# Hyena/mLSTM layer: unread matmuls between the filter layers, a new order of the head's loads, size sums on GpSimd

## The chip, the cores and the metric

One Trainium2 chip, 8 cores, one launch. Every core runs the same program; the first stages are computed by all cores alike, the later ones for each core's own strip of the grid. The metric is the device time in microseconds of the slowest core. Engines: PE (TensorE), DVE (VectorE), ACT (ScalarE), POOL (GpSimd), SP (SyncE, which here only issues DMAs).

## The reference

A layer of a hybrid model runs on 128 prompt tokens and 1024 sample tokens: modulated RMS norm, a projection, a Hyena long convolution beside a chunkwise mLSTM, an output projection and a gated convolutional FFN. The change touches the computation of the Hyena filter and its spectrum, and of the first modulation vectors:

```python
z = jnp.concatenate([t, jnp.cos(bands * wpos), -jnp.sin(bands * wpos)], axis=-1)
h = jnp.sin(fr * (z @ w1 + b1))
h = jnp.sin(fr * (h @ w2 + b2))
h = jnp.sin(fr * (h @ w3 + b3))
h = h @ w4
h = h * jnp.concatenate([decay, decay], axis=-1)
hf, hb = h[:, :D_HY], h[:, D_HY:]
k = jnp.concatenate([hf, zeros, hb[:0:-1]], axis=0)
k = k / jnp.sum(jnp.abs(k), axis=0, keepdims=True)
...
mod = jax.nn.silu(c) @ ada_w[l] + ada_b[l]      # six vectors, for the sample and for the prompt
```

The spectrum of k is needed for the convolution, and the sum of the absolute values ("sizes") for its scale.

## The kernel before, in words

The function `filter_and_spectra` is the head of the program, its first 110 us. Each engine has its own instruction list, and semaphores tie the lists together; an engine works its list in order, so what stands behind a waiting instruction waits too. The order on every list is written by hand.

**Loads.** SP issues the head's loads on one queue: filter inputs and layer weights, then the eight modulation parts (`ada`, 1 MB each, a ring of four buffers, so part p waits until part p - 4 is multiplied, `part_done`), and between them the decay tables (three groups of three tiles, 768 KB each), the transform matrices (`forward_raw`), and 13 small loads of parameter rows (`loads`, read with `rows_in`). Behind the parts come the nine loads of the tokens, which wait for `part_done` too, and the next weight units.

**Filter network.** TensorE, ScalarE and VectorE run three layers in two halves each (`mlp_half`, `scale_product`, `mlp_argument`). ScalarE makes the sine of a half and right after it scales the next layer's product of that half. Then come modulation parts 0 and 1 (`ada_part`: four matmuls of 512 columns, recorded as eight passes), and the tile loop.

**Tile loop.** The filter has nine tiles (NT = 9, the last is the prompt's). For tile j TensorE makes the product with the last filter weights (six passes into two banks), VectorE multiplies by the decay (the taps, L2077, into `summed`), ScalarE rounds (`k_hi`, L1968) and takes absolute values (`size`, L1971), GpSimd subtracts the first half of the rounding (`k_lo`, L1752), VectorE takes the larger of the two size halves (`take_size`, L2044) and subtracts the second half (`split_second_half`, L2049). `summed` and `size` have two buffers. TensorE sums the sizes of tile j - 2 over the partitions with a column of ones (`sum_sizes`, L1802, two passes) and does a modulation part (L1794). Behind tile 2 it transposes five blocks of parameter rows; behind tile 7 it transposes the finished modulation group (`turn_group`, L1785), which ScalarE copies out of PSUM (`copy_group`, L1923) ahead of its tile 6. VectorE adds the bias of the modulation at tile 8 (`modulation`).

**Behind the loop.** The size sums are needed before the spectrum is complete: the filter's bias times the sum is added to row 0 of tile 0, and for the prompt to row 0 of tile 8 (`add_bias`, L2098 and L2103; `biased_row_hi` on ScalarE, L1961; `biased_row_lo` on VectorE, L2108). TensorE does spectrum(0), the last size sum, spectrum(1) (which waits for the biased row), spectrum(2), a transpose of the sums, the prompt's spectrum and nine more spectra; ScalarE copies out half of each (L1990) and rounds the next weight unit (L218) once the prompt's spectrum is done, and GpSimd subtracts (L222) and combines.

Of the kernel before, what the change touches and what calls it, by code (L numbers as in the profile page):

```python
# [1524 lines left out]
def filter_buffers(nc):  # L1525

    with Phase(nc, "filt") as m:
# [3 lines left out]
            h_hi=m.sb("h_hi", [P, FW], F32R), h_lo=m.sb("h_lo", [P, FW], F32R), part_rows=m.sb("part_rows", [P, 2, AW]),  # L1531
# [5 lines left out]
def filter_and_spectra(nc, io, mem, dram, buffers, k_hi, k_lo, norm, stage, spec_out):  # L1537
# [8 lines left out]
    with Phase(nc, "kt") as ph:  # L1546
        rows, ada, wide, w4, w4_pm, h, h_hi, h_lo, part_rows, decay, vec, turn_vec, summed, size = (buffers[n] for n in (
            "rows", "ada", "wide", "w4", "w4_pm", "h", "h_hi", "h_lo", "part_rows", "decay", "vec", "turn_vec", "summed", "size"))
        kept, bias_rows = w4_pm[0:1], part_rows[:, 1, :]
# [54 lines left out]
        size_mm = ph.sem("sizes_summed")  # L1604
        sums_copied = ph.sem("sums_copied")
# [31 lines left out]
        PARTS_AT_TILE = {j: j + 1 for j in range(1, PARTS - 1)}  # L1637
        ROWS_AT = 2
# [35 lines left out]
        def _(sp):  # L1674
# [24 lines left out]
            for p in range(PARTS):  # L1699
# [8 lines left out]
                if p == 2:  # L1708
                    sp.wait_ge(zeroed, 1)
                    for dst, src in loads:  # L1710
                        sp.dma_start(dst, src).then_inc(rows_in, 16)
                if p == 3:
                    load_decays(1)
                if p == 4:
                    load_decays(2)
# [22 lines left out]
        def _(pool):  # L1738
# [9 lines left out]
            for i in range(FORWARD_PIECES):  # L1748
                split_forward_lo(nc.gpsimd, 1, slice(UNIT // FORWARD_PIECES * i, UNIT // FORWARD_PIECES * (i + 1)))
            for j in range(NT):  # L1750
                pool.wait_ge(k_hi_done, j + 1)
                nc.gpsimd.tensor_tensor(k_lo[:, 0, j, :], summed[:, j % 2, 0], k_hi[:, 0, j, :].bitcast(F32),  # L1752
                                        ALU.subtract).then_inc(k_lo_done, 1)
            step = Chain(pool, pool_step)
# [11 lines left out]
        def _(pe):  # L1766
            def mlp_half(layer, i):

                if layer:
                    pe.wait_ge(sin_done, 2 * layer - 1 + i)  # L1770
# [27 lines left out]
            def sum_sizes(j):  # L1798

                pe.wait_ge(largest, j + 1)  # L1800
                row = 0 if j < NT - 1 else 32
                nc.tensor.matmul(ps[row:row + 1, SIZE_BANK, :], mem["ones"][:, 0:1], size[:, j % 2, 0, :],  # L1802
                                 start=j in (0, NT - 1), stop=j in (NT - 2, NT - 1)).then_inc(size_mm, 1)
# [6 lines left out]
            def spectrum(g):  # L1810
# [7 lines left out]
                for i in range(2):  # L1818
                    for q in range(2):
                        if g % 3 < 2:  # L1820
                            sine, r, x = kind_of(g), residue(kind_of(g), i, q), kind_of(g)
                        else:
# [3 lines left out]
                                       lambda t, _: k_hi[:, x, 2 * r + t, on], lambda t, _: k_lo[:, x, 2 * r + t, on], range(2))  # L1826
                last.then_inc(full, 1)
# [19 lines left out]
            for i in range(2):  # L1847
                mlp_half(2, i)
            pe.wait_ge(cond_ready, 1)
            for p in range(2):  # L1850
                ada_part(p)
# [3 lines left out]
            for j in range(NT):  # L1855
# [11 lines left out]
                if j == TURN_AT:  # L1867
                    turn_group(0)
                if j >= 2:
                    sum_sizes(j - 2)  # L1870
                if j in PARTS_AT_TILE:
                    ada_part(PARTS_AT_TILE[j])
            pe.wait_ge(tapped, 2 * NT - 2)
            sum_sizes(NT - 2)
# [3 lines left out]
            pe.wait_ge(bias_added, 1)  # L1878
            sum_sizes(NT - 1)
# [3 lines left out]
            spectrum(1)  # L1883
# [24 lines left out]
        def _(act):  # L1908
# [54 lines left out]
            for j in range(NT):  # L1963
                if j == TURN_AT - 1:
# [3 lines left out]
                nc.scalar.activation(k_hi[:, :, j, :], summed[:, j % 2], ACT.Copy).then_inc(k_hi_done, 1)  # L1968
                if j >= 2:
                    act.wait_ge(size_mm, j - 1)  # L1970
                nc.scalar.activation(size[:, j % 2], summed[:, j % 2], ACT.Abs).then_inc(sized, 1)  # L1971

            def copy_sums():
                for i, n in enumerate((NT - 1, NT)):
                    act.wait_ge(size_mm, n)
# [3 lines left out]
            for i in range(2):  # L1979
                biased_row_hi(i)  # L1980
# [29 lines left out]
        def _(dve):  # L2010
# [52 lines left out]
            for j in range(NT):  # L2063
                i, bank = j % 2, 2 * (j % 2)
                if j - 1 == TURN_AT:
                    modulation(0)
# [26 lines left out]
            def add_bias(i):  # L2093
                partition = 32 * i
                row = bias_rows[partition:partition + 1, :]
                dve.wait_ge(size_mm, NT - 1 + i)
# [13 lines left out]
            add_bias(0)  # L2110
            take_size(NT - 1)
            biased_row_lo(0)
# [3 lines left out]
            biased_row_lo(1)  # L2116

# [897 lines left out]
```

## Time and profile before

| | |
|---|---|
| median of 3 runs | 679.62 us (679.24 to 680.23) |
| the profiled execution | 680.26 us |
| its span on the slowest core (core 2) | 678.2 us |
| spans of the eight cores | 670.8 to 678.2 us |
| busy in the span: PE, DVE, ACT, POOL | 627.9, 393.4, 205.8, 156.4 us |

The span runs from the first to the last instruction of a core; the time of an execution holds a little more. In the views, "idle before <- releaser" is how long an engine stood before an instruction, and what ended the wait. PEclk is the granted TensorE clock, as a share of 2.4 GHz, so 0.50 is 1.2 GHz. Matmuls are pipelined: two starts in a row tell more than one duration. A view may merge instructions that follow one another (x8); the DMA view gives the time from issue to landing.

### The profile page before, as it was taken

The page shows a single profiled execution, that of the slowest core. Times are in us where ns is not written, and L with a number is a line of the kernel's source. Part 1 is how long each engine was busy: PE and PEld are TensorE (multiplying, and loading weights), DVE is VectorE, ACT ScalarE, POOL GpSimd, SP SyncE. Part 2 cuts the span into 40 slices and gives each one's busy share as a digit, 9 for nine tenths or more (in the row PEclk, how much of TensorE's full clock was granted, in tenths as well). Part 3 has the DMA queues.
Part 4 walks back from the last instruction along what each step waited for, and adds up shares of the span by engine and source line. Part 5 has one row for each costly group of instructions (what it writes and reads, how often), then busy time and mean ns, then how long its engine had stood idle before and what let it go on. Part 6 is the DMA issues. An engine that isn't in the chain of part 4 may idle for free. (4 is left out here: it accounts for less than half of the span.)

```text
span 678.2 us, 10106 instructions; the slowest of 8 cores (670.8 to 678.2 us)
## 1 busy us (share of the span) xinstructions
PE 627.9 (93%) x4071; PEld 565.0 (83%) x4071; DVE 393.4 (58%) x881; ACT 205.8 (30%) x335; POOL 156.4 (23%) x140
## 2 busy tenths in 40 slices
PE   4597997899999999999999897999999999999995
PEld 1244797776778989999998797999897999999995
DVE  2387547931112442498898744645955888888212
ACT  3356597411212322224212543000123322222001
POOL 2343198722020220240000405345000001101000
PEclk9999798899999999999999999599999999999999
DMA  5999261479780106544337898990325777776740
GB/s 137 318 339 326 66 215 66 173 233 337 233 277 1 62 1 193 155 151 147 118 40 263 261 302 269 325 292 27 124 97 188 227 209 223 208 222 197 238 152 35
DMA packets 74278, 126.25 MB, mean 186 GB/s; under 512 B 5133, under 2 KB 62197, under 8 KB 68599
## 3 DMA queue, kind: packets, MB, share of 16 engines
q1 hardware_dynamic: 73795, 125.56, 58.8%
q8 instruction: 32, 0.52, 0.4%
q14 instruction: 15, 0.12, 0.1%
q10 hardware_dynamic: 436, 0.04, 0.0%
HBM read 110.30 MB, written 15.29 MB: 185 GB/s over the span
## 5 line engine op out<-in xcount | busy, mean ns | idle before, releaser
L2504 PE MATMUL psum<-strip_squares,strip_weights 128*128 128x180 f32 (+1 forms) x896 | 142.4, 321 | 0.9 <-DVE strip_squares L2888 0.8
L2504 PEld LDWEIGHTS psum<-strip_squares,strip_weights 128*128 128x128 f32 x896 | 140.4, 190 | 2.6 <-issue 1.6
L260 PE MATMUL psum<-head_big_hi,w_hi 128*128 128x256 f32 (+3 forms) x386 | 104.2, 337 | 3.2 <-POOL head_big_lo L679 3.2
L2905 DVE SCALAR_TENSOR_TENSOR strip_conv_acc<-psum,par,strip_conv_acc 128x120 f32<-128x120 f32 (+1 forms) x352 | 92.3, 339 | 17.7 <-ACT strip_conv_acc L2734 17.7
L262 PE MATMUL psum<-head_big_lo,w_hi 128*128 128x256 f32 (+3 forms) x386 | 100.8, 328 | 0.0
L264 PE MATMUL psum<-head_big_hi,w_lo 128*128 128x256 f32 (+3 forms) x386 | 100.6, 328 | 0.0
L260 PEld LDWEIGHTS psum<-head_big_hi,w_hi 128*128 128x128 f32 x386 | 67.8, 193 | 16.6 <-issue 12.3
L262 PEld LDWEIGHTS psum<-head_big_lo,w_hi 128*128 128x128 f32 x386 | 67.7, 192 | 4.2
L264 PEld LDWEIGHTS psum<-head_big_hi,w_lo 128*128 128x128 f32 x386 | 67.6, 193 | 4.3
L915 POOL TENSOR_TENSOR w_lo<-w_raw,w_hi 128x2048 fp32r<-128x2048 f32 (+1 forms) x6 | 28.1, 4682 | 103.8 <-ACT w_hi L1121 103.8
L2734 ACT ACTIVATE strip_conv_acc<-psum,par 128x144 f32<-128x144 f32 x44 | 20.7, 471 | 81.9 <-PE psum L2504 81.7
L2489 POOL TENSOR_TENSOR strip_gated<-strip_conv_acc 128x144 f32<-128x144 f32 x22 | 10.3, 489 | 150.7 <-DVE strip_conv_acc L2905 150.7
L2504 PE MATMUL psum<-strip_gated,strip_weights 128*128 128x144 f32 x352 | 43.3, 286 | 0.0
L2504 PEld LDWEIGHTS psum<-strip_gated,strip_weights 128*128 128x128 f32 x352 | 43.2, 190 | 0.0
L260 PE MATMUL psum<-w_hi,head_big_hi 128*128 128x272 f32 (+1 forms) x144 | 41.4, 287 | 0.0
L264 PE MATMUL psum<-w_hi,head_big_lo 128*128 128x272 f32 (+1 forms) x144 | 41.0, 285 | 0.0
L262 PE MATMUL psum<-w_lo,head_big_hi 128*128 128x272 f32 (+1 forms) x144 | 41.0, 285 | 0.0
L1227 ACT ACTIVATE head_stage<-psum,par 128x1154 f32<-128x1154 f32 x8 | 10.5, 1314 | 58.7 <-PE psum L264 58.7
L260 PEld LDWEIGHTS psum<-w_hi,head_big_hi 128*128 128x128 f32 x144 | 27.2, 189 | 0.0
L262 PEld LDWEIGHTS psum<-w_lo,head_big_hi 128*128 128x128 f32 x144 | 27.2, 189 | 0.0
L264 PEld LDWEIGHTS psum<-w_hi,head_big_lo 128*128 128x128 f32 x144 | 27.2, 189 | 0.0
L1477 DVE SCALAR_TENSOR_TENSOR hyx_x<-psum,par,hyx_x 128x1154 f32<-128x1154 f32 x4 | 5.7, 1420 | 36.5 <-ACT hyx_x L1227 36.5
(338 smaller groups left out, 1029.5 us busy)
## 6 DMA issues: line engine op xcount, KB each, us to landing
strip_weights<-ffn_w_up SPq DMA_DIRECT2D x22, 1024.0 KB, 6.2
later_ada<-ada_w SPq DMA_DIRECT2D x16, 1024.0 KB, 9.0
filt_ada<-ada_w SPq DMA_DIRECT2D x8, 1024.0 KB, 13.7
w_raw<-w_in SPq DMA_DIRECT2D x8, 1024.0 KB, 8.5
strip_weights<-ffn_w_down SPq DMA_DIRECT2D x8, 1024.0 KB, 6.3
strip_weights<-w_in SPq DMA_DIRECT2D x6, 1024.0 KB, 12.7
rownorm_x<-x_sample SPq DMA_DIRECT2D x8, 512.0 KB, 10.4
scratch_kt<-kt_spec SPq DMA_DIRECT2D x4, 1024.0 KB, 4.5
```

The source lines that it names most:

```text
L260: ins = nc.tensor.matmul(out, wh, x_hi(k, i), start=begin, stop=False)
L262: ins = nc.tensor.matmul(out, wh, x_lo(k, i), start=False, stop=False)
L264: ins = nc.tensor.matmul(out, wl, x_hi(k, i), start=False, stop=end)
L915: nc.gpsimd.tensor_tensor(weight_part("lo", u), raw(u), weight_part("hi", u).bitcast(F32), ALU.subtract)\
L1227: nc.scalar.activation(target(n), product_at(n), ACT.Identity, scale=w[1], bias=bias).then_inc(center_done, 1)
L1477: stt(out=out, in0=src[:, 0:WT], scalar=w[0], in1=out, op0=ALU.mult, op1=ALU.add).then_inc(tap_done, 1)
L2489: gtt(g[:, n, :], acc[:, (4 * i + 2 + j) % 8, :], acc[:, (4 * i + j) % 8, :], ALU.mult).then_inc(gated, 1)
L2504: ins = nc.tensor.matmul(out, weight_block(u, k, j), x_of(k), start=first and k == 0, stop=last and k == n - 1)
L2734: A(own_grid(acc[:, n % 8, :]), strip_grid(up_bank(n))[:, :, 1:1 + OWN_W], ACT.Identity, scale=tap_weight(i, loc, 4), bias=ffn_bias(i, loc ...
L2905: ins = stt(out=out, in0=strip_grid(up_bank(n))[:, r0 + dy:r1 + dy, 1 + dx:1 + dx + OWN_W], scalar=tap_weight(i, loc, t), in1=out, op0=ALU ...
```

## The change

- TensorE gets matmuls of ones by ones whose result nobody reads (`keep_busy`): 5 and 3 ahead of the two halves of layers 1 and 2, and 8 behind layer 2.
- Modulation part 1 moves from ahead of tile 0 to behind it. The other parts stay where they were.
- On SP's queue decay group 1 moves ahead of part 2; decay group 2 and the small rows move behind part 3. TensorE's five transposes of rows go behind tile 3, VectorE's copies of them into tile 4.
- GpSimd adds up the sizes of tiles 0 to 6 in a new buffer (`size_sum`, `add_sizes`), behind its subtract of the tile after. TensorE sums that buffer once and tiles 7 and 8 by themselves. ScalarE's sizes wait for the addition (`size_added`) instead of TensorE's sum.
- The size sum of tile 8 goes into the middle of spectrum(1). The rounding of the biased row of tile 0 goes ahead of the sizes of tile 8 on ScalarE, and its subtract ahead of the maximum on VectorE.
- The copies of the modulation group go behind tile 6 on ScalarE, their transposes behind tile 8 on TensorE, the modulation itself behind the second biased row on VectorE.

```diff
@@ -1528,7 +1528,7 @@
             w4=m.sb("w4", [P, 2 * DH]), w4_pm=m.sb("w4_pm", [P, 2, DH]), h=m.sb("h", [P, FW]),
-            h_hi=m.sb("h_hi", [P, FW], F32R), h_lo=m.sb("h_lo", [P, FW], F32R), part_rows=m.sb("part_rows", [P, 2, AW]),
+            h_hi=m.sb("h_hi", [P, FW], F32R), h_lo=m.sb("h_lo", [P, FW], F32R), part_rows=m.sb("part_rows", [P, 2, AW]), size_sum=m.sb("size_sum", [P, DH]),
             decay=m.sb("decay", [P, NT, DH]), vec=m.sb("vec", [P, 4]), turn_vec=m.sb("turn_vec", [P, 4]), warm_out=m.sb("warm_out", [P, 8]),
@@ -1546,7 +1546,7 @@
             "rows", "ada", "wide", "w4", "w4_pm", "h", "h_hi", "h_lo", "part_rows", "decay", "vec", "turn_vec", "summed", "size"))
-        kept, bias_rows = w4_pm[0:1], part_rows[:, 1, :]
+        kept, bias_rows, size_sum = w4_pm[0:1], part_rows[:, 1, :], buffers["size_sum"]
         w4_hi, w4_lo = k_hi[:, :, NT - 1, :], k_lo[:, :, NT - 1, :]
@@ -1602,6 +1602,7 @@
         size_mm = ph.sem("sizes_summed")
+        size_added = ph.sem("sizes_added")
         sums_copied = ph.sem("sums_copied")
@@ -1634,8 +1635,8 @@
-        PARTS_AT_TILE = {j: j + 1 for j in range(1, PARTS - 1)}
-        ROWS_AT = 2
+        PARTS_AT_TILE = {j: j + 1 for j in range(PARTS - 1)}
+        ROWS_AT = 3
         FORWARD_PIECES = 4
@@ -1705,14 +1706,13 @@
                     sp.dma_start(forward_raw(1), io["k_fwd"][0]).then_inc(forward_in[1], 16)
-                if p == 2:
+                if p == 1:
+                    load_decays(1)
+                if p == 3:
+                    load_decays(2)
                     sp.wait_ge(zeroed, 1)
...
                         sp.dma_start(dst, src).then_inc(rows_in, 16)
-                if p == 3:
-                    load_decays(1)
-                if p == 4:
-                    load_decays(2)
                 if p == FORWARD_AFTER:
@@ -1747,10 +1747,21 @@
                 split_forward_lo(nc.gpsimd, 1, slice(UNIT // FORWARD_PIECES * i, UNIT // FORWARD_PIECES * (i + 1)))
+            def add_sizes(j):
...
+                pool.wait_ge(largest, j + 1)
+                if j == 0:
+                    nc.gpsimd.tensor_copy(size_sum[:], size[:, 0, 0, :]).then_inc(size_added, 1)
+                    return
+                pool.wait_ge(size_added, j)
+                nc.gpsimd.tensor_tensor(size_sum[:], size_sum[:], size[:, j % 2, 0, :], ALU.add).then_inc(size_added, 1)
...
             for j in range(NT):
...
                                         ALU.subtract).then_inc(k_lo_done, 1)
+                if j and j < NT - 1:
+                    add_sizes(j - 1)
             step = Chain(pool, pool_step)
@@ -1764,9 +1775,15 @@
         def _(pe):
+            def keep_busy(times):
...
+                for _ in range(times):
+                    nc.tensor.matmul(ps[:, 2, 0:P], mem["ones"][:], mem["ones"][:], start=True, stop=True)
...
             def mlp_half(layer, i):
                 if layer:
+                    keep_busy(5 - 2 * i)
                     pe.wait_ge(sin_done, 2 * layer - 1 + i)
@@ -1797,17 +1814,20 @@
-                pe.wait_ge(largest, j + 1)
+                if j < NT - 2:
+                    pe.wait_ge(size_added, NT - 2)
+                else:
+                    pe.wait_ge(largest, j + 1)
                 row = 0 if j < NT - 1 else 32
-                nc.tensor.matmul(ps[row:row + 1, SIZE_BANK, :], mem["ones"][:, 0:1], size[:, j % 2, 0, :],
-                                 start=j in (0, NT - 1), stop=j in (NT - 2, NT - 1)).then_inc(size_mm, 1)
+                nc.tensor.matmul(ps[row:row + 1, SIZE_BANK, :], mem["ones"][:, 0:1], size[:, j % 2, 0, :] if j >= NT - 2 else size_sum[:],
+                                 start=j != NT - 2, stop=j >= NT - 2).then_inc(size_mm, 1)
...
-            def spectrum(g):
+            def spectrum(g, then_size=None):
@@ -1824,6 +1844,8 @@
                                        lambda t, _: k_hi[:, x, 2 * r + t, on], lambda t, _: k_lo[:, x, 2 * r + t, on], range(2))
+                    if then_size and i == 0:
+                        sum_sizes(then_size)
                 last.then_inc(full, 1)
@@ -1846,9 +1868,9 @@
                 mlp_half(2, i)
+            keep_busy(8)
             pe.wait_ge(cond_ready, 1)
-            for p in range(2):
-                ada_part(p)
+            ada_part(0)
             pe.wait_ge(h_lo_done, 2)
@@ -1864,23 +1886,20 @@
                         turn_rows(r)
-                if j == TURN_AT:
+                if j == NT - 1:
                     turn_group(0)
-                if j >= 2:
-                    sum_sizes(j - 2)
                 if j in PARTS_AT_TILE:
...
             pe.wait_ge(tapped, 2 * NT - 2)
+            sum_sizes(NT - 3)
             sum_sizes(NT - 2)
...
             spectrum(0)
-            pe.wait_ge(bias_added, 1)
-            sum_sizes(NT - 1)
             pe.wait_ge(tapped, 2 * NT)
...
             pe.wait_ge(biased_lo, 1)
-            spectrum(1)
+            spectrum(1, then_size=NT - 1)
             spectrum(2)
@@ -1961,23 +1980,24 @@
             for j in range(NT):
-                if j == TURN_AT - 1:
+                if j == TURN_AT:
                     copy_group(0)
...
                 nc.scalar.activation(k_hi[:, :, j, :], summed[:, j % 2], ACT.Copy).then_inc(k_hi_done, 1)
+                if j == NT - 1:
+                    biased_row_hi(0)
                 if j >= 2:
-                    act.wait_ge(size_mm, j - 1)
+                    act.wait_ge(size_added, j - 1)
                 nc.scalar.activation(size[:, j % 2], summed[:, j % 2], ACT.Abs).then_inc(sized, 1)
             def copy_sums():
-                for i, n in enumerate((NT - 1, NT)):
-                    act.wait_ge(size_mm, n)
+                for i in range(2):
+                    act.wait_ge(size_mm, 2 + i)
                     nc.scalar.activation(part_rows[32 * i:32 * i + 1, 0, :], ps[32 * i:32 * i + 1, SIZE_BANK, :], ACT.Copy)\
...
-            for i in range(2):
-                biased_row_hi(i)
+            biased_row_hi(1)
             for g in range(12):
@@ -2062,8 +2082,6 @@
                 i, bank = j % 2, 2 * (j % 2)
-                if j - 1 == TURN_AT:
-                    modulation(0)
                 dve.wait_ge(product_done, j + 1)
@@ -2093,7 +2111,7 @@
                 row = bias_rows[partition:partition + 1, :]
-                dve.wait_ge(size_mm, NT - 1 + i)
+                dve.wait_ge(size_mm, 2 + i)
                 dve.wait_ge(bias_in, 32)
@@ -2108,12 +2126,13 @@
             add_bias(0)
+            biased_row_lo(0)
             take_size(NT - 1)
-            biased_row_lo(0)
             split_second_half(NT - 1)
...
             biased_row_lo(1)
+            modulation(0)
```

## Rows read from the trace of the kernel before

**Rows 1.** Windows view, 10 to 70 us (start:end us, busy us per engine, PEclk, DMA share, GB/s)
```profile
10.00:70.00 60.00, 43.96 (x178) 20.73 (x177) 38.43 (x64) 29.17 (x38) 21.03 (x16) 0.99 0.99 319
```

**Rows 2.** Timeline, end of the head (start us, us, engine, line, operation, [idle before <- releaser])
```profile
80.91 1.92 ACT L218 ACTIVATE w_hi<-w_raw 128x2048 fp32r<-128x2048 f32 x1 [1.48 <-PE psum L264]
...
82.90 4.63 POOL L222 TENSOR_TENSOR w_lo<-w_raw,w_hi 128x2048 fp32r<-128x2048 f32 x1 [14.47 <-ACT w_hi L218]
...
109.62 0.07 DVE L1250 MEMSET head_big_hi<- 128x16 f32 x1 [1.83 <-PEq L284]
```

**Rows 3.** Part loads: tile and DMA views (last issue; landing), PE, then core 7
```profile
L1703 SPq DMA_DIRECT2D filt_ada<-ada_w x8: 351/620/2992, 9.8 to 40.4; - x8
...
filt_ada<-ada_w SPq DMA_DIRECT2D x1, 1024.0 KB, 12.8
...
27.62 1.89 PE L1794 MATMUL psum<-filt_ada,par 128*2 128x512 f32 x8 [5.05 <-DMA filt_ada<-ada_w]
...
L1703 SPq DMA_DIRECT2D filt_ada<-ada_w x8: 328/548/3094, 9.5 to 42.4; - x8
...
filt_ada<-ada_w SPq DMA_DIRECT2D x1, 1024.0 KB, 8.5
```

**Rows 4.** Timeline of PE: part 2 alone, then the starts of two tiles
```profile
33.36 1.47 PE L1794 MATMUL psum<-filt_ada,par 128*2 128x512 f32 x8
34.76 0.62 PE L260 MATMUL psum<-head_big_hi,filt_h_hi 64*128 64x512 f32 x1
...
43.78 0.62 PE L260 MATMUL psum<-head_big_hi,filt_h_hi 64*128 64x512 f32 x1
...
47.31 0.63 PE L260 MATMUL psum<-head_big_hi,filt_h_hi 64*128 64x512 f32 x1
```

**Rows 5.** Timeline of PE: one transpose of 128x128
```profile
13.48 0.42 PE L1777 MATMUL psum<-ident,filt_rows 128*128 128x128 f32 x1
```

**Rows 6.** Timeline of POOL and DVE, tiles 6 and 7
```profile
58.13 1.27 POOL L1752 TENSOR_TENSOR head_big_lo<-filt_summed,head_big_hi 128x512 fp32r<-128x512 f32 x1 [4.74 <-ACT head_big_hi L1968]
...
59.88 0.68 DVE L2049 TENSOR_TENSOR head_big_lo<-filt_summed,head_big_hi 128x512 fp32r<-128x512 f32 x1
...
60.03 1.66 POOL L1752 TENSOR_TENSOR head_big_lo<-filt_summed,head_big_hi 128x512 fp32r<-128x512 f32 x1 [0.62 <-ACT head_big_hi L1968]
...
61.03 1.21 DVE L2044 TENSOR_TENSOR filt_size<-filt_size 128x512 f32<-128x512 f32 x1 [0.30 <-ACT filt_size L1971]
```

**Rows 7.** Timeline of DVE and ACT, tiles 6 and 7
```profile
52.69 1.29 DVE L2077 TENSOR_TENSOR filt_summed<-psum,filt_decay 128x512 f32<-128x512 f32 x2 [0.44 <-PE psum L264]
...
54.55 2.42 ACT L1923 ACTIVATE filt_part_rows<-psum 2x512 f32<-2x512 f32 x4 [1.58 <-PE psum L1794]
...
57.00 1.06 ACT L1968 ACTIVATE head_big_hi<-filt_summed 128x1024 fp32r<-128x1024 f32 x1
...
58.91 1.04 ACT L1968 ACTIVATE head_big_hi<-filt_summed 128x1024 fp32r<-128x1024 f32 x1
```

**Rows 8.** Windows view, idle time before the last size sum, and after it
```profile
66.45:68.40 1.95, 0.00 (x0) 0.00 (x0) 1.44 (x3) 1.82 (x3) 1.52 (x1) 1.00 0.94 315
...
69.10:75.20 6.10, 6.07 (x22) 4.39 (x23) 4.36 (x8) 1.23 (x2) 0.00 (x0) 0.50 0.36 124
```

**Rows 9.** Timeline of DVE, PE and ACT, tile 8 to spectrum(1)
```profile
62.77 1.27 DVE L2077 TENSOR_TENSOR filt_summed<-psum,filt_decay 128x512 f32<-128x512 f32 x2
...
65.91 0.67 DVE L2098 TENSOR_TENSOR filt_part_rows<-psum,filt_part_rows 1x512 f32<-1x512 f32 x1
...
69.13 1.86 PE L1802 MATMUL psum<-filt_size,ones 128*1 128x512 f32 x2 [2.70 <-DVE filt_size L2044]
...
70.92 0.29 PEld L260 LDWEIGHTS psum<-head_big_hi,w_hi 128*128 128x128 f32 x1 [1.71 <-issue]
...
71.09 0.68 DVE L2098 TENSOR_TENSOR filt_part_rows<-psum,filt_part_rows 1x512 f32<-1x512 f32 x1 [0.91 <-issue]
...
75.99 0.60 ACT L1990 ACTIVATE head_stage<-psum 128x512 f32<-128x512 f32 x1 [1.77 <-PE psum L264]
```

## The prediction

> **What bounds the kernel now.** I read the windows first, to see what the head of the program (its first 110 us, the only part the change touches) is short of; then the queue and its landings; then one tile of the loop, engine by engine; then the last tile, step by step.
>
> From 10 to 70 us the DMA engines are full: busy share 0.99, 319 GB/s [rows 1]. The head is a bucket that fills at a fixed rate, so when the last modulation part arrives depends on the bytes ahead of it and hardly on who waits for it. At the other end, the prompt spectrum releases ScalarE's rounding of the next weight unit at 80.91; GpSimd, which has waited 14.47 us for that, starts at 82.90, and the next stage begins at 109.62 [rows 2]. That stretch isn't touched, so I take the start of this rounding as the finish line: by what it moves, the kernel's end moves.
>
> On this core, the slowest, the last of the eight parts was issued at 40.4 and took 12.8 us, so it was there at 53.2; part 1 kept TensorE waiting for 5.05 us until 27.62 [rows 3]. Between the two lies the tile loop, in which a tile takes 47.31 - 43.78 = 3.53 us of TensorE [rows 4]. Behind 53.2 lies a serial tail through ScalarE, VectorE, GpSimd and TensorE.
>
> **The change, part by part.**
>
> *Part 1 behind tile 0; decays and rows reordered.* The wait of 5.05 us leaves the way of tile 0. But the queue carries the same transfers: decay group 1 now goes ahead of part 2, group 2 ahead of the rows and part 4, and nothing that was ahead of part 7 disappears. I keep 53.2 for it. On core 7 the same part left at 42.4 and took 8.5 us, landing at 50.9 [rows 3], 2.3 us sooner; I use 2.3 to either side as bounds. On SP's queue the 13 row loads move behind one more part and both decay groups; part 4 and later wait for multiplied parts anyway, and the queue has a backlog of some 13 us to cover a late issue. Gain 0, ends -2.3 and +2.3.
>
> *The unread matmuls*: 24 by the code (5 and 3 ahead of the halves of two layers, 8 behind the last; the description says 28). The trace holds none. The nearest row is a 128x128 transpose at 0.42 us [rows 5]: five of these ahead of a layer make 2.1 us, 4.2 for two layers, if the clock stays at its lower level, 1.2 GHz; at 2.4 GHz the layers' own products would get shorter instead. Either way the 5.05 us that TensorE would wait for part 1 cover it: 0, and up to 4.2 without that cover.
>
> *Sizes off TensorE.* A part alone takes 34.76 - 33.36 = 1.40 us up to the next product [rows 4]. A product with its gap is some 1.73, so the two passes of a size sum are the other 0.40 of a tile's 3.53; a tile becomes 3.13. Where the landings set the pace that is worth nothing, but TensorE can now catch up.
>
> *Sizes on GpSimd.* GpSimd gets a second 128x512 operation per tile. One takes 1.27 us alone. One that began at 60.03, while VectorE's subtract ran until 60.56, ended at 61.69, 1.13 after it; VectorE's maximum, begun at 61.03 inside that, ended at 62.24, 0.55 after GpSimd [rows 6]. These operations exclude one another. A tile needs 2 x 1.13 + 2 x 0.55 = 3.36 us of whatever they share, more than TensorE's new 3.13, so by tile 6 GpSimd is 0 to some 1.2 us late. The Trainium skill, page "Perfetto Trace Analysis", section "Optimizing Scalar/DVE Operations", says that offloading between VectorE and GpSimd might not help, since they share an SBUF read port; by that rule this edit gives a loss, which is the first rival below.
>
> *The group copy behind tile 6.* Before, ScalarE's four copies (2.42 us) began at 54.55, once part 7 was multiplied, and tile 6's rounding came after them at 57.00, tile 7's at 58.91 [rows 7]. Now tile 6's rounding and size (58.91 - 57.00 = 1.91 us) go first. Its taps end at 52.69 + 1.29 = 53.98, so the copies start at 55.9 if GpSimd is on time and at 57.1 if it is 1.2 late, because that size now waits for GpSimd's addition; I take 56.5. Tile 7's rounding follows 2.45 later, at 58.95 (58.35 to 59.55), where it was before: the new wait takes the place of the old.
>
> *The tail.* From 58.95: rounding 1.06, GpSimd's subtract 1.27 to 61.35, VectorE's maximum 0.55 behind it to 61.9, GpSimd's last addition 1.13 to 63.05. Only then may TensorE sum, twice, and spectrum(0) is queued behind the sums. TensorE's last real work before that is tile 8's product, at about 58.1 (53.2 + 1.40 + 2 x 1.73). In the trace its granted clock fell 2.0 us after the last matmul of an idle time, and stood at 0.50 for the next 6.1 us of work [rows 8]; I take that here too. A sum of two passes is then 70.92 - 69.13 = 1.79 us [rows 9], and two end at 66.7. Of spectrum(0)'s 24 matmuls, 12 run at 0.214 us (20 of them filled 70.92 to 75.2 before) until 69.2, the rest at half of that: end 70.5 (69.3 if all are fast, 71.8 if none). VectorE meanwhile: subtract to 63.6, then taps, and 3.14 from taps to bias product (65.91 - 62.77), so 66.85; the bias chain of two VectorE steps (0.68), ScalarE (0.60) and VectorE (0.68) ends at 69.5, or 70.6 behind one operation of GpSimd. So spectrum(1) starts at 70.5 against 70.92: what the earlier rounding of the biased row gains, the late sums eat. The last sum, now inside spectrum(1), ends 1.3 + 0.9 later at 72.7 and lets the second bias product start at 72.8, against 71.09. From there ScalarE's second spectrum copy came 4.90 later, at 75.99, of which 1.77 were a wait for spectrum(1) at half clock [rows 9]; that wait is gone, so 75.9. The finish line moves by -0.1.
>
> *Ahead of tile 4* the new order makes a hole: rows and part 4 land behind both decay groups, so TensorE stands for some 2 us more. If its clock falls there, tile 4 costs (1.89 - 1.40) more for its part and six passes of 0.2 for its product, 1.7 us; TensorE, 0.40 a tile quicker, makes 1.1 to 1.2 good over three tiles. I count 0.6.
>
> *The modulation on VectorE* and its four transposes on TensorE move behind the last bias and tile 8, beside ScalarE's copies and TensorE's idle time: 0; in VectorE's chain it would be some 0.5.
>
> Sum: -0.1 + 0.6 = **+0.5 us** on the profiled execution's 680.26 (its span 678.2 and 2.06 around it), so 680.8. That execution lies 0.64 above the median of the runs, 679.62; for the median I forecast 680.1.
>
> **The rivals.**
>
> *Slower: GpSimd sets the pace.* If its two operations run back to back and VectorE gets in only behind both, each of tiles 4, 5 and 6 is 1.13 us later at ScalarE's size: 3.4, less the 0.6 that the middle value holds, so +3.3 in all, 682.9. For it: the exclusion in the rows; against it: VectorE's operation often stands waiting when the first of the two ends. It decides once a tile needs more than 3.53 us of the port. Chance 0.18.
>
> *Slower: the half clock in both places.* The hole ahead of tile 4 is not made good (1.7 for 0.6) and spectrum(0) runs at half clock to its end (71.8 for 70.5): +2.9, 682.5. For it: the clock fell after 2.0 us of rest before. Chance 0.16.
>
> *Faster: the landing gives way.* If part 7 comes at 50.9, as on core 7, TensorE at 3.13 a tile can follow, and copies and all behind them come up to 2.3 sooner: -1.8 in all, 677.8. Against it: the bytes are the same. Chance 0.24, with the case in which GpSimd is on time as well and the sums run at full clock.
>
> *The unread matmuls don't lift the clock*, or come late behind the layers' weights: up to 4.2 us in a place where 5.05 are waited; it leaves the forecast as it is.
>
> **How the numbers follow.** No change that can be told (within 0.2%, 1.36 us, about what a measurement of this kernel can tell) is likeliest, 0.42; its own range is 678.3 to 681.0. The slower rivals hold 0.34, the faster 0.24. The range 677.5 to 682.8 takes in the early landing and the half clock and leaves out the far part of the first rival and of the faster case.
>
> **What would show it.** Right: part 7 used at about 53; the copies starting at 56 to 57 and tile 7's rounding at about 59; TensorE idle between tile 8 and the first sum near 63, granted clock 0.50 in spectrum(0) and 1.00 in spectrum(1); the rounding of the next unit within 1.4 us of 80.9. Wrong: part 7 used before 52, sums before 62, or VectorE's maxima and subtracts at 1.7 us and more in every tile (then GpSimd holds on to both its operations).

## The result and the profile after

The changed kernel takes 684.08 us in the median against 680.14 for the kernel before, beside it on the same chip: a ratio of 1.0065, 95% interval 1.0045 to 1.0085. The ratio is that of the means of the fast executions, 684.4 and 680.0 us; one slow execution of the kernel before, 704.21 us, stands only in its median. So the change is slower by 4.4 us; the forecast was 680.1, at most 682.8. The profiled execution took 687.13 us, some 3 above the median, and its slowest core (core 6) spans 685.1.

Nearly all of the profiled execution's loss (687.13 against 680.26) arises in the head. First the windows view of core 6 (start:end us, length, busy us of PE, PEld, DVE, ACT, POOL, PEclk, DMA share, GB/s), the counterpart of [rows 1]:

```profile
10.00:70.00 60.00, 49.94 (x184) 26.67 (x184) 36.92 (x52) 26.86 (x35) 28.52 (x22) 0.65 0.95 305
...
36.00:62.00 26.00, 26.00 (x83) 11.66 (x80) 14.79 (x23) 9.66 (x11) 12.25 (x11) 0.50 0.95 312
```

Between 36 and 62 us TensorE is busy without a break, at a granted clock of 0.50, 1.2 GHz. No wait of the engine is visible there: the loss is inside its instructions. The timeline of the same core at the end of the head, to be read against [rows 2]:

```profile
87.59 1.92 ACT L218 ACTIVATE w_hi<-w_raw 128x2048 fp32r<-128x2048 f32 x1 [1.58 <-PE psum L264]
...
89.58 4.64 POOL L222 TENSOR_TENSOR w_lo<-w_raw,w_hi 128x2048 fp32r<-128x2048 f32 x1 [13.90 <-ACT w_hi L218]
...
116.39 0.07 DVE L1250 MEMSET head_big_hi<- 128x16 f32 x1 [1.97 <-PEq L284]
```

From the finish line to the next stage it is 28.8 us, as before (28.7), so the head ends 6.7 us later than on the slowest core before. On the eight cores the finish line lies at 81.4 to 87.6 us; before, at 79.3 to 81.1. TensorE's timeline on core 6, the counterpart of [rows 3] and [rows 4]:

```profile
9.37 2.50 PE L1781 MATMUL psum<-ones 128*128 128x128 f32 x10 [1.54 <-DMA filt_layer_w<-hy_filt_w]
...
21.40 1.04 PE L1811 MATMUL psum<-filt_ada,par 128*2 128x512 f32 x8
...
28.01 1.89 PE L1811 MATMUL psum<-filt_ada,par 128*2 128x512 f32 x8 [2.57 <-DMA filt_ada<-ada_w]
...
34.39 1.89 PE L1811 MATMUL psum<-filt_ada,par 128*2 128x512 f32 x8 [1.61 <-DMA filt_ada<-ada_w]
...
51.55 1.24 PE L260 MATMUL psum<-head_big_hi,filt_h_hi 64*128 64x512 f32 x2
...
54.42 1.89 PE L1811 MATMUL psum<-filt_ada,par 128*2 128x512 f32 x8
56.24 1.24 PE L260 MATMUL psum<-head_big_hi,filt_h_hi 64*128 64x512 f32 x2
```

The duration of a part with no size sum beside it is a clock gauge: 1.04 us at 2.4 GHz, 1.89 at 1.2. The unread matmuls do lift the clock (part 0 takes 1.04; 1.89 before), the wait for part 1 takes it away again, and behind it every part is a 1.89: a tile takes 56.24 - 51.55 = 4.69 us instead of 3.53.

Core 7 got its clock back at 44 us. The same timeline there, PE first, then DVE, ACT and POOL, answers [rows 4, 6, 7, 9]:

```profile
45.98 1.04 PE L1811 MATMUL psum<-filt_ada,par 128*2 128x512 f32 x8
46.95 0.86 PE L260 MATMUL psum<-head_big_hi,filt_h_hi 64*128 64x512 f32 x2
...
49.66 0.86 PE L260 MATMUL psum<-head_big_hi,filt_h_hi 64*128 64x512 f32 x2
...
52.37 1.04 PE L1811 MATMUL psum<-filt_ada,par 128*2 128x512 f32 x8 [0.91 <-DMA filt_ada<-ada_w]
...
63.83 1.87 PE L1822 MATMUL psum<-filt_size_sum,ones 128*1 128x512 f32 x2 [3.35 <-POOL filt_size_sum L1757]
...
56.29 1.76 DVE L2069 TENSOR_TENSOR head_big_lo<-filt_summed,head_big_hi 128x512 fp32r<-128x512 f32 x1
...
73.44 0.68 DVE L2116 TENSOR_TENSOR filt_part_rows<-psum,filt_part_rows 1x512 f32<-1x512 f32 x1 [1.61 <-issue]
...
56.90 2.41 ACT L1942 ACTIVATE filt_part_rows<-psum 2x512 f32<-2x512 f32 x4
59.60 1.06 ACT L1987 ACTIVATE head_big_hi<-filt_summed 128x1024 fp32r<-128x1024 f32 x1 [0.29 <-DVE filt_summed L2095]
...
81.38 1.92 ACT L218 ACTIVATE w_hi<-w_raw 128x2048 fp32r<-128x2048 f32 x1 [1.58 <-PE psum L264]
...
61.98 1.70 POOL L1757 TENSOR_TENSOR filt_size_sum<-filt_size_sum,filt_size 128x512 f32<-128x512 f32 x1
```

At full clock a tile is 49.66 - 46.95 = 2.71 us, and TensorE waits for the landing of part 7, as forecast. Still the finish line is at 81.38, about where it was (81.10 on this core before): what TensorE wins is waited off at GpSimd's last addition (3.35 us). So there are two losses, one ahead of tile 7's product and one behind it.

### The profile page after: what moved, and what is told of

It reads as the page before. It is cut to its first block and busy times, and to the rows that moved or that the text cites. A ratio compares the mean times of both kernels' runs of the same rounds, so it can differ in the third digit from the quotient of the medians.

```text
span 685.1 us, 10189 instructions; the slowest of 8 cores (674.1 to 685.1 us)
## 1 busy us (share of the span) xinstructions
PE 640.7 (94%) x4107; PEld 574.9 (84%) x4107; DVE 397.7 (58%) x881; ACT 205.9 (30%) x335; POOL 166.4 (24%) x147
## 3 DMA queue, kind: packets, MB, share of 16 engines
q1 hardware_dynamic: 73795, 125.56, 57.4%
## 5 line engine op out<-in xcount | busy, mean ns | idle before, releaser
L262 PEld LDWEIGHTS psum<-head_big_lo,w_hi 128*128 128x128 f32 x386 | 67.3, 191 | 4.2
L2508 POOL TENSOR_TENSOR strip_gated<-strip_conv_acc 128x144 f32<-128x144 f32 x22 | 10.3, 490 | 150.6 <-DVE strip_conv_acc L2924 150.6
L1227 ACT ACTIVATE head_stage<-psum,par 128x1154 f32<-128x1154 f32 x8 | 10.5, 1314 | 58.4 <-PE psum L264 58.4
```

Of the source, the lines that this page charges most:

```text
L262: ins = nc.tensor.matmul(out, wh, x_lo(k, i), start=False, stop=False)
L1227: nc.scalar.activation(target(n), product_at(n), ACT.Identity, scale=w[1], bias=bias).then_inc(center_done, 1)
```

## The experiments

The head is split at the start of tile 7's product: ahead of it lies the loop, behind it the tail up to the finish line. Each entry is the mean over the eight cores of one profiled execution, in us; the ratio is that of the times.

| kernel | tile 7's product | finish line | between | ratio to before, 95% interval |
|---|---|---|---|---|
| before | 55.35 | 80.36 | 25.01 | 1 |
| before, a second execution (e11) | 55.27 | 80.77 | 25.50 | 1 |
| after | 56.77 | 84.10 | 27.33 | 1.0065 (1.0045 to 1.0085) |
| e1 parts and loads alone | 55.42 | 80.57 | 25.15 | 1.0024 (1.0006 to 1.0041) |
| e2 sizes on GpSimd alone | 58.24 | 84.41 | 26.18 | 1.0053 (1.0033 to 1.0073) |
| e3 after, unread matmuls in the loop | 55.18 | 81.65 | 26.46 | 1.0049 (1.0017 to 1.0080) |
| e4 after, sums back on TensorE | 56.08 | 81.79 | 25.71 | 1.0035 (1.0011 to 1.0059) |
| e5 e2 and unread sums | 54.65 | 80.76 | 26.12 | 1.0027 (1.0007 to 1.0047) |
| e6 tail alone | 56.07 | 82.09 | 26.02 | 0.9996 (0.9986 to 1.0007) |
| e7 24 unread matmuls alone | 54.88 | 79.45 | 24.56 | 1.0011 (0.9996 to 1.0025) |
| e8 before, unread matmuls in the tail | 55.04 | 78.83 | 23.79 | 1.0001 (0.9992 to 1.0010) |
| e9 before, unread matmuls in all waits | 53.64 | 77.43 | 23.79 | 0.9975 (0.9958 to 0.9992) |
| e10 after, old order of parts and loads | 58.00 | 84.14 | 26.14 | 1.0034 (1.0017 to 1.0052) |
| e12 e5, addition ahead of subtract | 55.20 | 81.04 | 25.84 | 1.0019 (1.0003 to 1.0035) |
| e13 after, clock held | 55.15 | 81.83 | 26.68 | 1.0023 (1.0008 to 1.0038) |
| e14 e5, last two additions on TensorE | 55.62 | 80.51 | 24.88 | 1.0012 (0.9997 to 1.0026) |

One execution's mean is good to about half a us (80.36 and 80.77 for the same kernel); single cores differ by 2. The diffs show only the lines that carry the edit, against the kernel that the row of the table starts from.

**e1.**
```diff
-        PARTS_AT_TILE = {j: j + 1 for j in range(1, PARTS - 1)}
+        PARTS_AT_TILE = {j: j + 1 for j in range(PARTS - 1)}
...
+                if p == 1:
+                    load_decays(1)
```


> The kernel before (680.1 us) with only two edits of the change: modulation part 1 behind tile 0, and the new order of the decay and row loads; the size sums stay in TensorE's tile loop. Theory 1 (without the size sums the tile loop leaves TensorE at 1.2 GHz, 4.70 us a tile, once a wait has brought the clock down): the sums are still there, so the clock comes back soon after the wait for part 1 or 2 and the time is 679.5 to 681.5. Theory 2 (GpSimd and VectorE exclude one another and set the pace): no second operation of GpSimd, so no change, 680. Theory 3 (the new order of loads brings parts and rows so late that TensorE waits): most of the loss is here, 683 to 684.

1.6 us slower by the times, no later by its finish lines: small, and where it arises isn't settled (the finish lines are 80.57 and 80.36 in the mean). It isn't theory 3, which wanted most of the loss here.

**e2.**
```diff
-                if j >= 2:
-                    sum_sizes(j - 2)
...
+                if j and j < NT - 1:
+                    add_sizes(j - 1)
```


> The kernel before (680.1 us) with only the sizes of tiles 0 to 6 added up by GpSimd, and TensorE's sums out of the tile loop (two sums behind it). Theory 1: the clock still rises near 31 us, where two products follow one another, but it stays down after the next wait; 4.70 us a tile and a granted clock of 0.50 for several tiles on the cores that wait, in all 682 to 684. Theory 2: 682.5 to 684 as well, but with the granted clock at 1.00 and VectorE's and GpSimd's 128x512 operations at 1.3 to 1.7 us in every tile from 40 us on. Theory 3: 680.

3.6 us, the largest share of the loss, by this edit alone. Core 1, windows and then PE's timeline:

```profile
36.00:62.00 26.00, 26.00 (x80) 11.37 (x79) 16.61 (x26) 13.20 (x16) 13.57 (x11) 1.00 0.89 297
```
```profile
38.06 1.89 PE L1806 MATMUL psum<-filt_ada,par 128*2 128x512 f32 x8
39.88 1.24 PE L260 MATMUL psum<-head_big_hi,filt_h_hi 64*128 64x512 f32 x2
...
42.75 1.89 PE L1806 MATMUL psum<-filt_ada,par 128*2 128x512 f32 x8
44.57 1.24 PE L260 MATMUL psum<-head_big_hi,filt_h_hi 64*128 64x512 f32 x2
```

By the granted clock (1.00) theory 2 would have it. The rows say otherwise: parts of 1.89 and a tile of 44.57 - 39.88 = 4.69 us are the lower clock. The column reads 1.00 up to the first change that it records, on this core at 72.5 us, and its clock had not risen before. Four cores have 1.89 in every part; the other four rise at 32 to 34 us and are back at 1.89 from part 5 on.

**e3.**
```diff
                 if j in PARTS_AT_TILE:
+                    keep_busy(3, SIZE_BANK)
                     ada_part(PARTS_AT_TILE[j])
```


> The changed kernel (684.1 us) with three more unread 128x128 matmuls ahead of each of the seven parts in the tile loop, 1.5 us a tile at 1.2 GHz and 0.75 at 2.4 GHz. Theory 1: the clock rises within some 3.5 us of the loop's start behind part 1 or 2, a tile falls from 4.70 to about 3.5 us, and the time to 680 to 681.5. Theory 2: the pace isn't TensorE's, 684. Theory 3: the waits for loads stay, and each tile is longer: 684 to 686.

Tile 7's product comes 1.6 us earlier than in the changed kernel and the finish line 2.5; part 2 on core 6 and parts 2 and 3 on core 7 still took 1.89. The time, with a wide interval, missed the expected 680 to 681.5.

**e4.**
```diff
+                if j >= 2:
+                    sum_sizes(j - 2)
```


> The changed kernel (684.1 us) with the size sums of the tiles back on TensorE in the loop and none on GpSimd; the unread matmuls, the new order of loads and of the tail stay. Theory 1: the two passes of a sum bring the clock back, 679.5 to 681.5. Theory 2: GpSimd's second operation is gone, 680 too, but then the granted clock may stay at 0.50. Theory 3: 683 to 684.

With the sums in the loop every part from part 4 on is back at 2.4 GHz on all eight cores. The time falls by 2.0 us (1.0065 to 1.0035, with intervals that overlap), not to 680: the rest of the change costs too.

**e5.**
```diff
+                if j >= 2:
+                    nc.tensor.matmul(ps[0:1, SIZE_BANK, :], mem["ones"][:, 0:1], h[:, 0:DH], start=True, stop=True)
```


> The kernel before with the sizes of tiles 0 to 6 added up by GpSimd, as in the second experiment, and in the place of each size sum in TensorE's tile loop a matmul of the same form (a column of ones by 512 columns) on data that is ready, its result unread. Theory 1 (what the loop lost with the sums is what brought the clock back): parts and products run as in the kernel before from tile 3 on, tile 8's product begins at 58 to 62 us on all cores, and the time is 679.5 to 681.5. Theory 2 (GpSimd's additions set the pace): the clock is up and the time stays at 682.5 to 684.

This separates the two: GpSimd still adds, TensorE does sums that nobody reads. Tile 7's product comes 3.6 us earlier than in e2, 0.7 earlier than before; so the loop's loss is the clock, and the sums were what brought it back. The times alone (1.0053 and 1.0027, 1.8 us apart) have intervals that overlap. The tail stays at 26.1. Core 0, timeline of ACT, POOL and DVE:

```profile
60.95 1.06 ACT L1987 ACTIVATE filt_size<-filt_summed 128x1024 f32<-128x1024 f32 x1 [1.16 <-POOL filt_size_sum L1758]
...
59.21 1.71 POOL L1758 TENSOR_TENSOR filt_size_sum<-filt_size_sum,filt_size 128x512 f32<-128x512 f32 x1
...
62.57 1.71 POOL L1758 TENSOR_TENSOR filt_size_sum<-filt_size_sum,filt_size 128x512 f32<-128x512 f32 x1
...
63.08 1.75 DVE L2065 TENSOR_TENSOR head_big_lo<-filt_summed,head_big_hi 128x512 fp32r<-128x512 f32 x1
64.75 1.28 DVE L2093 TENSOR_TENSOR filt_summed<-psum,filt_decay 128x512 f32<-128x512 f32 x2
```

ScalarE's size of tile 7 waits for GpSimd's addition of tile 5, and VectorE's subtract is stretched from 0.68 to 1.75 by the addition of tile 6. Tile 8's taps (64.75) come 10.5 us behind tile 7's product (54.23), and so they do on all eight cores, whether the clock was down for 3.4 or for 10.3 us of their tail; in e8 it is 8.4. These 2.1 us are GpSimd's and not the clock's.

**e6.**
```diff
-                if j == TURN_AT - 1:
+                if j == TURN_AT:
                     copy_group(0)
...
-            spectrum(1)
+            spectrum(1, then_size=NT - 1)
```


> The kernel before (680 us) with only the edits behind the loop: group copies behind tile 6, their transposes behind tile 8, the modulation at the end, the biased row of tile 0 rounded early, the last size sum inside spectrum(1). As I predicted (the moves cancel out): finish lines at 79 to 81 us, 679.5 to 680.7. Against it stands the fourth experiment, whose tile 8 products began up to 4 us earlier than before but whose finish lines came 1.4 later in the mean of the cores: if that is these edits, finish lines of 81 to 83 us and 681 to 682.5.

No change by the times, as I had predicted. Its finish lines are 1.7 us later in the one profiled execution, 0.7 of it ahead of tile 7's product, which these edits don't touch. The other 1.0 is theirs: with the last size sum inside spectrum(1), VectorE's second bias product begins 9.06 us behind tile 8's taps where the clock holds (core 1 of e4, which has these edits too), against 7.48 in e8, and the finish line stands 7.93 behind it in both. On the three cores of e4 without a clock fall in the tail (1, 3, 5) it is 24.9 from tile 7's product to the finish line, against 23.8. Why the times of e6 show nothing of it isn't settled.

**e7.**
```diff
                 if layer:
+                    keep_busy(5 - 2 * i)
                     pe.wait_ge(sin_done, 2 * layer - 1 + i)
...
+            keep_busy(8)
```


> The kernel before with only the 24 unread matmuls between the filter layers. As I predicted (covered by the wait for part 1): no change, 679.5 to 680.7; the clock rises near 13 us and falls again in the wait for part 1. If they stand in the way of the layers: the filter network ends 2 to 4 us later, more than the 5 us of wait can always hide, and the time is 681 to 684.

No change that can be told. The clock rises at the first layers and falls around the wait for part 1; the part then takes 1.87 to 1.89 us on all cores.

**e8.**
```diff
+                keep_busy(4)
                 pe.wait_ge(group_copied, SIDES * (g + 1))
...
             spectrum(0)
+            keep_busy(6)
```


> The kernel before with unread matmuls in two waits of its tail: four ahead of the transposes of the modulation group, six between spectrum(0) and the last size sum (0.25 us each at 2.4 GHz). Theory 1 (a wait costs once by itself and once more through the clock behind it): the granted clock no longer falls at 58 or 68 to 72 us, the cores that had their finish line at 80.5 to 81.1 us come to about 79.6 as the two that kept the clock, and the time falls by 1 to 1.5, to 678.5 to 679. If the half clock is hidden behind VectorE's chain: no change, 680.

From tile 7's product to the finish line it is 23.78 to 23.80 us on every core, 23.76 to 26.58 before: all of that scatter was the clock. The time did not follow (1.0001): the mean finish line moved by 1.5 us, and the slowest of eight cores, whose later stages scatter by several us, hardly shows that: the stretch behind the head takes 562 to 569 us, by core, in the two executions of the kernel before.

**e9.**
```diff
             ada_part(0)
+            keep_busy(16)
             ada_part(1)
...
                 if j == ROWS_AT:
+                    keep_busy(5)
                     pe.wait_ge(rows_in, 16 * n_rows)
```
(and the edits of e7 and e8)

> The kernel before with unread matmuls in every wait of its head: the 24 of the change between and behind the filter layers, 16 between parts 0 and 1, 5 ahead of the rows' wait behind tile 2, and the 4 and 6 of the eighth experiment in the tail. Theory 1 (what counts is the clock behind each wait): the granted clock stays up from 14 to 80 us, part 1 takes 1.04 us instead of 1.89, tile 7's product begins with its part's landing at 53 to 54 us on all cores instead of 54.4 to 56.5, the finish line comes 23.8 behind it, at 77 to 78, and the time falls by 1.5 to 3, to 677 to 678.5. If the matmuls stand in the way of what they wait for: 680 to 681.

Faster than both kernels: 678.6 us in the median, 1.7 under before by the ratio. Core 3, PE:

```profile
21.67 3.84 PE L1770 MATMUL psum<-ones 128*128 128x128 f32 x32
27.16 1.04 PE L1801 MATMUL psum<-filt_ada,par 128*2 128x512 f32 x8 [1.65 <-DMA filt_ada<-ada_w]
...
30.57 1.04 PE L1801 MATMUL psum<-filt_ada,par 128*2 128x512 f32 x8
31.55 0.85 PE L260 MATMUL psum<-head_big_hi,filt_h_hi 64*128 64x512 f32 x2
```

With 16 more behind part 0 the wait for part 1 is 1.65 us and its clock stays. Seven cores run so; on core 0 parts 1 and 2 still took 1.89 and 1.49.

**e10.**
```diff
-            ada_part(0)
+            for p in range(2):
+                ada_part(p)
```
(and the old order of loads)

> The changed kernel (684.1 us) with part 1 back ahead of tile 0 and the old order of decay and row loads. If the 1.6 us that the first experiment measured are the order of loads, and the shares of the edits add up: 682 to 683. If the order of loads is worth nothing by itself, as its finish lines said (80.6 against 80.4 us in the mean): 684.

Against the changed kernel the ratio falls from 1.0065 to 1.0034, some 2.1 us, which agrees with e1, though the intervals overlap; as there, nothing of it shows in the mean finish line (84.14 against 84.10).

**e11.** 

> The kernel before once more, unchanged, for a second look at its head: how much the finish lines of one execution say. In the first look tile 7's product began at 54.4 to 56.5 us and the finish line followed 23.8 to 26.6 later, 80.4 us in the mean of the cores. If these depend on the kernel: 80.0 to 80.8. If the place at which each core's clock falls is luck: single cores differ by 2 us and the mean by up to 1.

Tile 7's product moved by up to 2.4 us on a single core (core 4, 54.54 and 56.98) and by 0.1 in the mean: where a core's clock falls changes between executions of one kernel, while the means agree, to 0.1 here and to 0.4 at the finish line.

**e12.**
```diff
             for j in range(NT):
+                if j and j < NT - 1:
+                    add_sizes(j - 1)
                 pool.wait_ge(k_hi_done, j + 1)
```


> The fifth experiment (sizes on GpSimd, unread sums in their place; 681.0 us) with GpSimd's addition of tile j - 1 ahead of its subtract of tile j. In the fifth, ScalarE's sizes of tile 7 waited 1.16 us for the addition of tile 5, which stood behind a subtract, and the finish line came 26.0 behind tile 7's product instead of 23.8. If it is the place on GpSimd's queue: 24 to 25 behind it, 679.5 to 680.3. If GpSimd and VectorE exclude one another (the work itself): 25.5 to 26.5, 681.

25.0 to 26.5, and 1.0019 inside e5's interval: as totals these don't decide. The rows say more: tile 8's taps come 9.4 to 9.6 us behind tile 7's product on all cores, against 10.5 in e5 and 8.4 in e8. So about half of the 2.1 us is the place on GpSimd's queue, and the other half stays.

**e13.**
```diff
                 if j == NT - 1:
+                    keep_busy(8, SIZE_BANK)
                     turn_group(0)
+                    keep_busy(10, SIZE_BANK)
+                else:
+                    nc.tensor.matmul(ps[0:1, SIZE_BANK, :], mem["ones"][:, 0:1], h[:, 0:DH], start=True, stop=True)
```


> The changed kernel (684.1 us) with an unread matmul of a size sum's form (a column of ones by 512 columns) behind each of the products of tiles 0 to 7, and with 8 and 10 unread 128x128 matmuls around the transposes of the modulation group, in the wait ahead of the last sums. If the clock is the larger part of the loss: parts at 1.04 us from tile 2 on, tile 7's product at 53 to 55 us on all cores instead of 53 to 61, the finish line at 81 to 82 in the mean of the cores instead of 84.1, and 681.5 to 682.5 us; the 1.5 to 2.5 that are left are GpSimd's additions. If the clock is not what costs the time: 684.

681.5 us, 1.0023 (0.0042 under the changed kernel's 1.0065, and the intervals don't overlap): two thirds of the loss go with the clock, in the changed kernel itself. On all cores tile 7's product begins at 53.5 to 55.9 us; the tail is 26.3 on six cores, which have no clock fall in it. Core 6, the starts of tiles 6 and 7:

```profile
51.83 0.86 PE L260 MATMUL psum<-head_big_hi,filt_h_hi 64*128 64x512 f32 x2
...
55.37 0.86 PE L260 MATMUL psum<-head_big_hi,filt_h_hi 64*128 64x512 f32 x2
```

A tile is 55.37 - 51.83 = 3.54 us again, the sum's form included.

**e14.**
```diff
-                if j and j < NT - 1:
+                if j and j < NT - 3:
                     add_sizes(j - 1)
...
+                if j >= NT - 2:
+                    sum_sizes(j - 2)
```


> The fifth experiment (681.0 us) with GpSimd adding up only tiles 0 to 4; TensorE sums tiles 5 and 6 in the loop as before, and GpSimd's sum once behind it. If it is GpSimd's last two additions, beside its last subtracts, that hold ScalarE's size of tile 7 and VectorE's subtract: the finish line comes 23.8 to 24.5 behind tile 7's product instead of 26.0, and the time is 679.5 to 680.3. If it is the second sum on TensorE at the end: still 25.5 to 26, 681.

On core 6, whose clock did not fall in the tail, the finish line is 23.79 behind tile 7's product, the value of e8; in e5 no core was under 25.9. The other cores add their clock falls to that (24.4 to 26.5). On all eight, VectorE's subtract ahead of tile 8's taps takes 0.68 again, and the taps come 8.4 to 9.2 behind tile 7's product instead of 10.5. So the last two additions are what held e5's tail. The mean of 24.9 and the ratio of 1.0012 still lie above what I expected. GpSimd now has only its subtracts there (core 6, with VectorE's subtract and taps below):

```profile
58.84 1.29 POOL L1762 TENSOR_TENSOR head_big_lo<-filt_summed,head_big_hi 128x512 fp32r<-128x512 f32 x1 [3.33 <-ACT head_big_hi L1986]
60.73 1.67 POOL L1762 TENSOR_TENSOR head_big_lo<-filt_summed,head_big_hi 128x512 fp32r<-128x512 f32 x1 [0.61 <-ACT head_big_hi L1986]
...
62.88 0.68 DVE L2067 TENSOR_TENSOR head_big_lo<-filt_summed,head_big_hi 128x512 fp32r<-128x512 f32 x1
63.48 1.27 DVE L2095 TENSOR_TENSOR filt_summed<-psum,filt_decay 128x512 f32<-128x512 f32 x2
```

## Why the prediction was wrong

**The step that failed** is the tile on TensorE: 3.53 us becomes 3.13 without the sums, "TensorE can now catch up". It became 4.69 on four cores up to tile 7 (1, 2, 5, 6), whose product there began at 59.2 to 60.9 us instead of 54.4 to 56.5, and 2.71 on the others once their clock had risen at 44 to 46 us. I had priced the two passes of a sum as work (0.40 us) and taken the clock of [rows 4] as given; e2 and e5 show that these passes brought it back. The work was mis-sized too: at 2.4 GHz the passes are worth 3.53 - 2.71 = 0.82 us, since the 1.40 that I took for a part alone was a part during which the clock still rose (46.95 - 45.98 = 0.97 on core 7). The signs were in the rows: part 1 at 1.89 in [rows 3] against 1.47 in [rows 4] is a lower clock at a place where the column of [rows 1] says 0.99, and I read it as the length of a part.

**The half clock as a rival** had 0.16, in two short places (ahead of tile 4 and in spectrum(0)), 2.9 us. Its first place became the whole loop. The hole ahead of tile 4 was not even needed: the wait for part 1 sufficed.

**GpSimd.** The exclusion was read rightly from [rows 6]: at full clock VectorE and GpSimd set the pace behind TensorE's 2.71. Its price came out larger than the 0 to 1.2 us that I allowed: 2.1 in the tail (tile 8's taps in e5 against e8), because ScalarE's size and VectorE's subtract stand behind the additions of tiles 5 and 6. The Trainium skill, page "Perfetto Trace Analysis", section "Optimizing Scalar/DVE Operations", says that the two engines share an SBUF read port, so that offloading operations between them might not help. The trace agrees with the sharing, though the work here came from TensorE: VectorE's subtract took 0.68 us, and 1.75 beside an addition.

**What held.** Part 7 on core 7 at 52.37 (forecast 53.2); the four cores at the lower clock used it at 57.4 to 59.1. On core 7 the tail came almost as worked out: copies at 56.90 (56.5), tile 7's rounding 59.60 (58.95), GpSimd's last addition done at 63.68 (63.05), the sums at half clock to 67.3 (66.7), second bias product 73.44 (72.8), finish line 81.38 (81.4, with the 0.6 for the hole). That the end agrees is in part luck: part 7 came 0.8 early, so the tail behind it was as much longer than worked out. The unread matmuls cost nothing that can be told (e7), for both of the reasons given: they stood in the way at 9.37 for 2.50 us, the layers behind them, two products in 0.81 us instead of 1.43, won back all but 0.6 (part 0 on core 6 at 21.40, before at 20.78), and the wait for part 1 covered that. The tail's moves were neutral by the times (e6), but not by the rows, which make them 1.1 us longer where the clock holds: the wait of 1.77 us that I set against the later bias product was one for spectrum(1) at the lower clock, as on core 2, and where the clock holds there is none to win back. Part 1 and the loads were counted at nothing and measured +1.6 in e1 and, undone, -2.1 in e10: inside my bounds of 2.3, and its place stays open.

**Adding up.** By the times: e2 3.6, of which 1.8 stay when the clock is restored (e5); e1 1.6; e7 0.7 and e6 -0.3, neither to be told from nothing. Together 5.6 against 4.4 measured; the intervals, 0.7 to 1.4 us to either side, allow that. Times and mean finish lines part by up to 2 us in single runs (e6 -0.3 and +1.7, e1 +1.6 and +0.2, e8 0.1 and -1.5), so how the third that e13 leaves divides between GpSimd's additions, the tail's moves and the loads is not shown.

## What to carry to other kernels

Before taking matmuls off TensorE, ask what else fills the engine between its waits: a short sum can be what brings the clock back and keeps it at 2.4 GHz for all the rest. Read the clock from the duration of one repeated instruction, not from its column alone, and give a wait two prices, its length and the slower work behind it; unread matmuls that end shortly before the wait does can save the second (e9: 1.7 us, with unread matmuls in all waits of the head). A second operation on GpSimd should not stand in the last links of a chain that runs through VectorE.

## What the runs showed of the hardware

- TensorE was busy 26.00 of 26.00 us and stayed at a granted clock of 0.50. From 28 to 62 us core 6 did parts of two columns, products of 64 rows and five transposes, with one wait of 1.61 us, and its clock did not rise; the same loop with two passes of a one-column sum per tile had it back by part 4 on all cores (e4).
- The same filler does not help all cores alike: three unread 128x128 matmuls a tile (e3) had the clock back at 29 to 35 us on six cores (on one of them it fell once more, from 35 to 39) and at 41 and 47 on the other two.
- A 128x512 subtract of VectorE took 0.68 us, and 1.75 while GpSimd worked on an addition of the same size (e5, core 0); with that addition gone it was 0.68 on all eight cores (e14).
- The profile's clock column reads 1.00 ahead of the first recorded change, whatever the clock (e2, parts of 1.89 under a 1.00).
